# Second and fourth of the first five transfers issued by ScalarE, in a hybrid decoder layer on eight cores

## The edit

SyncE issues pieces 0, 2 and 4, and then, as before, the weights. ScalarE issues pieces 1 and 3 as its first two instructions, ahead of the activation that brings its table load, into a DMA queue of its own. Contents, destinations, semaphores and the order in which they are awaited stay.

```diff
+        def start_block(n):
+            k = k_piece(0, n)
+            width = (k.stop - k.start) * (XW + PC)
+            return (start_stage[:, k, :].rearrange("p k e -> p (k e)"),
+                    start[k.start * P * (XW + PC):k.stop * P * (XW + PC)].rearrange("(p e) -> p e", e=width))
 
         @block.sync
         def _(sp):
-            def load_start(n):
...
-            for n in range(XQ):
-                load_start(n)
+            for n in range(0, XQ, 2):
+                sp.dma_start(*start_block(n)).then_inc(landed(0, n)[0], 16)
             for n in range(pieces_of(1)):
                 load_piece(1, n)
...
         @block.scalar
         def _(act):
...
+            for n in range(1, XQ, 2):
+                act.dma_start(*start_block(n)).then_inc(landed(0, n)[0], 16)
             act.wait_ge(const_ready, 1)
             act.activation(primed[:], ones[:, 0:1].bitcast(F32), ACT.Sigmoid)
             for n in range(XQ):
                 start_hi(n)
```

## The program it belongs to

```python
h = jnp.einsum("bsd,de->bse", x, w_in[l]) + b_in[l]          # x (1, 2048, 1024)
(c_a, c_glu, c_gate, g_u, g_v, g_gate, xq, x_gate) = jnp.split(h, ..., axis=-1)
y_conv = _conv_branch(c_a, c_glu, ...)                       # GLU, conv, LayerNorm, swish
y_gmlp = _gmlp_branch(jax.nn.gelu(g_u), jax.nn.gelu(g_v), ...)
y_xatt = _mem_xattn(xq, mem, w_kv[l], b_kv[l])
y = jnp.concatenate([y_conv * silu(c_gate), y_gmlp * silu(g_gate), y_xatt * silu(x_gate)], -1)
x = _layernorm(ALPHA * x + (jnp.einsum("bse,ed->bsd", y, w_out[l]) + b_out[l]), ln_g[l], ln_b[l])
```

## Where the time went without the edit

| | |
|---|---|
| Time, median of 3 runs (lowest to highest) | 227.29 us (226.87 to 227.85) |
| Profiled execution: its own time | 226.6 us |
| Profiled execution: span of its slowest core, core 7 | 224.8 us |
| Spans of the eight cores | 223.9 to 224.8 us |
| TensorE busy on core 7, granted clock | 95%, 0.993 |
| Share of the chain that ended last: TensorE, DMA, VectorE | 92%, 3%, 2% |
| TensorE of core 7 waits for VectorE's L868 | 1.0 us, once |
| TensorE of core 0 waits for L868 | never |
| Issue to landing, five start transfers | 2.7 to 10.4 us |

### Profiler output for the unedited kernel

One profiled execution on the slowest core, in us unless ns is written; L12 is line 12 of the kernel. 1 busy time (PEld: TensorE's weight loads), 2 busy tenths in 40 slices (PEclk: granted clock), 3 DMA queues, 4 the chain that ended last, 5 costly groups with the idle time before them and its releaser, 6 DMA issues.

```text
span 224.4 us, 3944 instructions; the slowest of 8 cores (223.9 to 224.8 us)
## 1 busy us (share of the span) xinstructions
PE 213.3 (95%) x1598; PEld 205.5 (92%) x1598; DVE 169.1 (75%) x322; ACT 112.5 (50%) x142; POOL 143.4 (64%) x78
## 2 busy tenths in 40 slices
PE   6599999999999999999999999999999999999980
PEld 6599999999999999999999999999999888888870
DVE  2385839997899995598999999992981696405675
ACT  5267375423544839996562486446443367332010
POOL 2155897897726989469778119999798815370031
PEclk9979999999999999999999999999999999999998
DMA  6997899997557776994699860675664666410022
GB/s 157 274 302 253 273 296 310 394 242 241 190 187 190 178 191 190 239 285 130 152 275 185 333 177 20 187 185 187 187 196 187 187 183 194 131 55 0 0 93 93
DMA packets 7633, 43.37 MB, mean 193 GB/s; under 512 B 832, under 2 KB 960, under 8 KB 3264
## 3 DMA queue, kind: packets, MB, share of 16 engines
q1 hardware_dynamic: 7616, 43.13, 64.9%
HBM read 42.08 MB, written 1.05 MB: 192 GB/s over the span
## 4 chain that ended last, share of the span: by engine, by line
PE 92%; DMA 3%; DVE 2%; issue 0%; SPq 0%; ACT 0%; DVEq 0%
PE banks L399 62%; PE banks L431 8%; PE banks L542 7%; PE banks L541 7%; PE banks L543 7%; DMA start_stage<-in_start 3%; PE banks L499 1%; PE banks L523 1%; PE banks L408 1%; DVE w_split L843 0%; SPq L344 0%; DVE x_lo L839 0%; DVE residual L1122 0%; DVE residual L1115 0%; ACT x_hi L644 0%
## 5 line engine op out<-in xcount | busy, mean ns | idle before, releaser
L764 POOL TENSOR_TENSOR w_split<-w_stage,w_split 128x1024 fp32r<-128x1024 f32 (+2 forms) x52 | 118.8, 2308 | 34.4 <-ACT w_split L597 34.2
L399 PE MATMUL banks<-x_hi,w_split 128*128 128x256 f32 (+1 forms) x512 | 93.5, 282 | 0.0
L399 PEld LDWEIGHTS banks<-x_hi,w_split 128*128 128x128 f32 x512 | 79.5, 188 | 0.0
L597 ACT CAST w_split<-w_stage 128x2048 fp32r<-128x2048 f32 (+2 forms) x37 | 63.5, 1725 | 27.2 <-PE banks L543 11.8
L399 PE MATMUL banks<-x_lo,w_split 128*128 128x256 f32 (+1 forms) x256 | 72.3, 283 | 0.0
L914 DVE SCALAR_TENSOR_TENSOR banks<-conv_in,columns,banks 128x256 f32<-128x256 f32 x174 | 70.6, 480 | 0.0
L399 PEld LDWEIGHTS banks<-x_lo,w_split 128*128 128x128 f32 x256 | 48.1, 188 | 0.0
L858 DVE TENSOR_TENSOR w_split<-w_stage,w_split 128x2048 fp32r<-128x2048 f32 x8 | 20.0, 2504 | 17.7 <-ACT w_split L597 17.7
L541 PE MATMUL banks<-w_split,y_split 128*128 128x512 f32 (+1 forms) x70 | 26.2, 375 | 0.0
L542 PE MATMUL banks<-w_split,y_split 128*128 128x512 f32 (+1 forms) x70 | 26.2, 374 | 0.0
L543 PE MATMUL banks<-w_split,y_split 128*128 128x512 f32 (+1 forms) x70 | 25.9, 370 | 0.0
(11 more groups left out here) (105 smaller groups left out, 254.0 us busy)
## 6 DMA issues: line engine op xcount, KB each, us to landing
w_stage<-in_weights SPq DMA_DIRECT2D x31, 1024.0 KB, 6.4
start_stage<-in_start SPq DMA_DIRECT2D x3, 544.0 KB, 8.9
out_rows<-in_out_rows SPq DMA_DIRECT2D x1, 1536.0 KB, 13.6
w_stage<-in_weights SPq DMA_DIRECT2D x4, 256.0 KB, 10.1
w_stage<-in_weights SPq DMA_DIRECT2D x2, 512.0 KB, 11.2
mem_stage<-in_mem SPq DMA_DIRECT2D x1, 1024.0 KB, 10.0
y_t<-in_bias_rows SPq DMA_DIRECT2D x1, 1024.0 KB, 12.1
residual<-in_x_rows SPq DMA_DIRECT2D x1, 1024.0 KB, 10.2
```

Of the source, the lines that this page charges most:

```text
L399: m = pe.matmul(dst, w, v, start=(n == 0), stop=(n == len(terms) - 1))
L597: act.copy(whl[:, j % WR, 0, e], wstage[:, j % WR, e]).then_inc(w_hi, 1)
L764: pool.tensor_tensor(whl[:, j % WR, 1, e], wstage[:, j % WR, e], whl[:, j % WR, 0, e].bitcast(F32), ALU.subtract).then_inc(w_lo_pool, 1)
```

## Expected

The prediction took the start as bound by the five transfers' bytes. Core 7: 224.8 + 1.6 - 1.0 = 225.4 us; core 0: 224.0 + 1.6 = 225.6 us; slowest-core loss 0.8, taken as 0.7: 228.0 us, range 226.7 to 229.3 us.

## Timing with the edit

The kernel needs nearly the same time, 0.33% more.

| | before | after |
|---|---|---|
| Time, median of 20 runs (lowest to highest) | 227.42 us (226.84 to 245.34) | 227.92 us (227.14 to 230.56) |
| Ratio after to before, 95% interval | | 1.0033 (1.0019 to 1.0048) |
| Profiled execution: its own time | 226.6 us | 229.78 us |
| Profiled execution: spans of the eight cores | 223.9 to 224.8 us | 223.0 to 226.7 us |

The kernel became 0.33% slower, about 0.75 us. Ratios, intervals and means over executions leave out disturbed executions, such as the highest time of before. Over nineteen executions of after the cores' mean span is 224.8 us and the slowest core's 225.9 us; the profiled one has 225.1 and 226.7 us.

A forecast was written before the change was run, and what follows sets the result against it.

The forecast's parts named there:

- the start is bound by bytes: Kernel start: bytes of five transfers bind, engines 0.87 and 0.93 busy; a second queue mostly reorders arrivals.
- the prediction's way to a gain: At the start, fuller engines (0.87 to 1.0) land pieces and weights about 1 us sooner: 226.3 us; chance of over 0.5% faster 0.13.
- the issue time saved, 0.4 us: At the start, a second queue takes away at most the 0.4 us by which piece 1 was issued after piece 0.
- pieces 2 and 3 share evenly: At the start, both share the engines and land near 11 us, instead of 8.33 and 10.98 us.
- panel 0 ends 1.6 us later: End of panel 0: near 18.7 us instead of near 17.1 us.
- the term for the work behind it: Panel 0 from TensorE's start on piece 2, near 13.4 us: four filling matmuls and three pieces of about 1.6 us each.
- up to 1.0 us of the delay is absorbed by a later wait: Core 7 at 40.57 us: TensorE's 0.99 us wait for VectorE absorbs up to 1.0 us; core 0 lacks this wait.
- The reason given: Core 7: VectorE is behind since a weight panel landed at 33.14 us, a landing that doesn't depend on the start's order.
- the slowest core loses 0.7 us: Whole kernel: slowest core loses about 0.8 us, taken as 0.7 us for less even sharing, giving 228.0 us.

## Looking back

### Why the prediction was right

The five start transfers, pieces 0 to 4, bring x and the first panel of weights, panel 0, and TensorE takes them in that order. The main cause of the measured 0.33% (1.0019 to 1.0048) is the order of arrival: piece 3, not needed until late, shares the DMA engines with piece 2, which TensorE waits for, and piece 1 shares them with piece 0. Piece 2 is taken up at 10.14 us instead of 8.37 us, mean of eight cores. A kernel with one queue that only waited for the pieces in pairs was 0.92% slower (0.59% to 1.25%), and one with piece 3 alone in ScalarE's queue 0.80% (0.52% to 1.07%); with piece 1 alone there it was 0.14% slower, not clear of none (-0.05% to 0.34%).

- **That the start is bound by bytes, so a second queue reorders and adds nothing.** Right. In the first 6.5 us the eight cores moved 1.00 MB each before and 0.98 MB after, in the mean, and piece 4, the last, was taken up at 12.54 us before and 12.55 us after. The fuller engines of the prediction's way to a gain, with every piece 1 us sooner, did not come. The Trainium skill says the same, on the page "DMA: Bandwidth & Descriptors", section "Issuing engines are not separate DMA queues": transfers started by different engines run on the same 16 DMA engines and interleave, and only issue time is saved. The bytes moved agree; the issue time saved, 0.4 us, didn't show, as piece 0 came late together with piece 1. With piece 1 alone in the second queue pieces 2 and 4 were taken up at 7.93 and 11.93 us, some 0.5 us sooner, so there a second queue seems to have given something back (the chip may have a part in it).
- **That pieces 2 and 3 share evenly and piece 2 lands near 11 us, 2.7 us later.** Right in kind, too large: 1.8 us in the mean, from 0.7 us on core 7 to 3.3 us on core 6. On core 0 the first 6.5 us split into 0.44 and 0.35 MB.
- **That panel 0 ends 1.6 us later.** Measured 1.65 us (17.37 to 19.02 us, means of eight cores), but this is luck twice over. It compares two profiled executions that lie 3.2 us apart in time, where the medians are 0.5 us apart; the changed kernel's mean span over nineteen executions, 224.8 us, less the 206.1 us behind panel 0 gives an estimate of at most 1.4 us. And two errors cancel in it. The arrival was late by less than forecast, and the term for the work behind it, four fillers and three pieces of about 1.6 us each, was priced at the full clock. On core 3 TensorE was idle for 3.50 us, the granted clock was 0.50 from 11.4 to 18.3 us, and 20 matmuls went out at 0.24 us instead of 0.13 us, some 2.1 us more. With TensorE kept busy by fillers no core of the profiled execution lost the clock, panel 0 ended 0.76 us later than in the kernel before with the same fillers, and the two times were 0.1% to 0.2% apart (226.62 and 226.34 us) instead of 0.33%. The Trainium skill has this on the page "TensorE: Matmul & The Clock Gate", in the section "Part 1: The HAM clock gate": an idle array's clock is taken down to 1.2 GHz. Core 3 agrees, with 0.50 after its 3.50 us of idle time, and the prediction should have asked which level the longer wait would leave behind.
- **That up to 1.0 us of the delay is absorbed by a later wait.** Right. In the profiled executions what follows panel 0 took 206.1 us on every core after (206.1 to 206.3 us), and 206.1 to 207.7 us before, 206.9 us in the mean: 0.8 us were swallowed. The waits for VectorE's L868 on cores 1, 2 and 7, of up to 1.0 us, are gone. The reason given was only half right: the weight landing near 33 us isn't fixed, and on core 7 it came 3.1 us sooner; this core gained 1.8 us, 0.5 us of them in panel 0 and 1.3 us behind it.
- **That the slowest core loses 0.7 us, to 228.0 us.** Measured about 0.75 us, 227.92 us, and within 0.5%, which had the chance of 0.52. The sum gave one loss to all cores; in the profiled executions the cores' mean span rose by 0.8 us (224.3 to 225.1 us), the slowest's by 1.9 us: the late pieces and the lost clock differ from core to core, and the metric takes the worst. That forecast and measurement agree to 0.1 us is partly luck.

It stays open why taking the pieces up in pairs in one queue costs more than the whole change, and how the 0.33% divides between the late arrival and the half clock behind it.

### What to carry to other kernels

Where transfers are awaited one after the other and the DMA engines are already busy, one queue in the order of need was the better order here: with a second queue the piece that was awaited shared the engines, and came only 0.5 us ahead of when the next one had come before (10.14 against 10.64 us). When a change lengthens an idle stretch of TensorE, price the matmuls behind it at the clock level that stretch leaves, and try fillers that end before the first real work, not behind it: here they alone took 0.23% (0.08% to 0.37%) off the time of the kernel before, though its cores' spans, 224.5 and 224.6 us for the longest, don't show where. On several cores read all of them; in the profiled executions the mean span moved by 0.8 us and the slowest by 1.9 us. And ask where a profiled execution lies among the others: the two compared here were 3.2 us apart, the medians 0.5 us.

### What the runs showed of the hardware that was not expected

- In the kernel before, the first 272 KB, alone at the head of one queue, were taken up at 3.5 to 4.7 us on all cores. With a second queue's 272 KB beside them, and nothing else in that queue, they came at 4.5 to 4.9 us on some cores and at 6.5 to 6.7 us on others of the same execution. Equal sharing alone would make one group. In the packets of the first 7 us the median lasts 88 ns and some that start between 3.5 and 6.5 us last 1.0 to 2.3 us, with one queue as with two; that a first piece not finished by then is caught by them fits the two groups, but wasn't tested.
- In the profiled execution of the kernel before, three of eight cores already had a stretch at a granted clock of 0.5 in panel 0, after a wait of 1.8 to 2.5 us, while others waited for up to 1.9 us and had none.
